# Low-rank product of the decay gate: high and low weight columns side by side in two passes

### What does this kernel compute?

```python
u = h @ W_in                                   # b_lr is 16 of its columns
log_a = jax.nn.log_sigmoid((b_lr @ b_gate_up) + b_gate_bias) / 16.0
o_b = gla_chunked(b_q, b_k, b_v, log_a)        # recurrence over tokens, needs log_a from its start
```

### What was edited?

The 16 low-rank weight columns and their 16 low rests now lie side by side as 32 columns of one weight tile. Each of 16 pairs of a block and a half of the tokens takes two matmuls, with hH and hL, in place of three; the result has 32 rows, the high weights' part and the low weights' part apart. Low by low is thereby computed too. The gate weights are loaded twice, one copy under the other, so that the next product, over 33 rows in place of 17, adds the two parts. The raw weights are loaded into the right half of the tile, and there is one small load more.

```diff
-        gup_sb = at("gup_sb", [RANK + 1, B_QK], F32, 201)
-        wlr_sb = at("wlr_sb", [P, KD, RANK], F32, 202)
-        wlrL = at("wlrL", [P, KD, RANK], F32R, 202)
-        wlrH = at("wlrH", [P, KD, RANK], F32R, 202.5)
+        gup_sb = at("gup_sb", [2 * RANK + 1, B_QK], F32, 201)
+        wlr_sb = at("wlr_sb", [P, KD, 2 * RANK], F32, 202)
+        wlrHL = at("wlrHL", [P, KD, 2 * RANK], F32R, 202)
...
-                    sp.dma_start(wlr_sb[:], wlr).then_inc(load_small, 16)
-                    sp.dma_start(gup_sb[0:RANK, :], gup).then_inc(load_small, 16)
-                    sp.dma_start(gup_sb[RANK:RANK + 1, :], gbias).then_inc(load_small, 16)
+                    sp.dma_start(wlr_sb[:, :, RANK:], wlr).then_inc(load_small, 16)
+                    for n in range(2):
+                        sp.dma_start(gup_sb[n * RANK:(n + 1) * RANK, :], gup).then_inc(load_small, 16)
+                    sp.dma_start(gup_sb[2 * RANK:2 * RANK + 1, :], gbias).then_inc(load_small, 16)
...
-            lrT = at("lrT", [RANK + 1, SEQ], F32, 172)
+            lrT = at("lrT", [2 * RANK + 1, SEQ], F32, 172)
...
-                            for m, (w, h) in enumerate(((wlrH, hH), (wlrH, hL), (wlrL, hH))):
-                                mm = pe.matmul(ps[0:RANK, 6 + half, :], w[:, k, :], h[:, k, toks],
-                                               start=(k == 0 and m == 0), stop=(k == KD - 1 and m == 2))
+                            for m, h in enumerate((hH, hL)):
+                                mm = pe.matmul(ps[0:2 * RANK, 6 + half, :], wlrHL[:, k, :], h[:, k, toks],
+                                               start=(k == 0 and m == 0), stop=(k == KD - 1 and m == 1))
...
-                    nc.scalar.copy(wlrH[:], wlr_sb[:]).then_inc(wlr_split, 1)
+                    nc.scalar.copy(wlrHL[:, :, 0:RANK], wlr_sb[:, :, RANK:]).then_inc(wlr_split, 1)
...
-                    nc.scalar.copy(lrT[0:RANK, :], ps[0:RANK, 6:8, :].rearrange("p b c -> p (b c)")).then_inc(lr_ready, 1)
+                    nc.scalar.copy(lrT[0:2 * RANK, :], ps[0:2 * RANK, 6:8, :].rearrange("p b c -> p (b c)")).then_inc(lr_ready, 1)
...
-                    nc.vector.tensor_tensor(wlrL[:], wlr_sb[:], wlrH[:].bitcast(F32), ALU.subtract).then_inc(wlr_split, 1)
+                    nc.vector.tensor_tensor(wlrHL[:, :, RANK:], wlr_sb[:, :, RANK:],
+                                            wlrHL[:, :, 0:RANK].bitcast(F32), ALU.subtract).then_inc(wlr_split, 1)
```

More of the change, by code:

```diff
@@ L1039, in _ @@
                 def _(act):
-                    act.wait_ge(load_small, 64 + 48)
+                    act.wait_ge(load_small, 64 + 64)
                     high_gates(act, 0)
-                    nc.scalar.copy(wlrH[:], wlr_sb[:]).then_inc(wlr_split, 1)
+                    nc.scalar.copy(wlrHL[:, :, 0:RANK], wlr_sb[:, :, RANK:]).then_inc(wlr_split, 1)
                     act.wait_ge(lr_psum, 1)
                     act.wait_ge(wlr_split, 3)
-                    nc.scalar.copy(lrT[0:RANK, :], ps[0:RANK, 6:8, :].rearrange("p b c -> p (b c)")).then_inc(lr_ready, 1)
+                    nc.scalar.copy(lrT[0:2 * RANK, :], ps[0:2 * RANK, 6:8, :].rearrange("p b c -> p (b c)")).then_inc(lr_ready, 1)
                     for p in range(B_PAIRS):
@@ L1539, in _ @@
                     project(1, 1)
-                    pe.wait_ge(load_small, 64 + 48 + 48)
+                    pe.wait_ge(load_small, 64 + 64 + 48)
                     transposes_h2(0, 0)
@@ L1660, in _ @@
                     low_tile(1, 1, KD + 2)
-                    dve.wait_ge(load_small, 64 + 48 + 48)
+                    dve.wait_ge(load_small, 64 + 64 + 48)
                     for u in range(2):
```

### What does the profiler show before the change?

One profiled execution on the slowest core, in us unless ns is written; L12 is line 12 of the kernel. 1 busy time (PEld: TensorE's weight loads), 2 busy tenths in 40 slices (PEclk: granted clock), 3 DMA queues, 4 the chain that ended last, 5 costly groups with the idle time before them and its releaser, 6 DMA issues. The chain is left out here.

```text
span 1381.1 us, 15433 instructions
## 1 busy us (share of the span) xinstructions
PE 1221.6 (88%) x6036; PEld 919.8 (67%) x6036; DVE 732.9 (53%) x1118; ACT 510.0 (37%) x714; POOL 109.4 (8%) x85
## 2 busy tenths in 40 slices
PE   5999998999998898889889998997399999999970
PEld 4888776776774575666668886886367676666640
DVE  4511225664654774376342224345577877777735
ACT  4512145455432424352331114331254544544510
POOL 0000000000000000000000000000213333223310
PEclk9999999999999999899999999997599999999995
DMA  5221400101001112111225213220859999999819
GB/s 198 77 99 46 116 20 31 49 4 45 1 1 61 31 47 77 61 39 43 80 83 205 84 38 137 92 76 31 325 196 359 349 360 351 345 348 351 327 39 365
DMA packets 51918, 192.93 MB, mean 140 GB/s; under 512 B 10226, under 2 KB 14595, under 8 KB 38275
## 3 DMA queue, kind: packets, MB, share of 16 engines
q1 hardware_dynamic: 40322, 166.74, 33.0%
q0 software_dynamic: 9216, 16.80, 3.4%
q10 hardware_dynamic: 2304, 8.39, 1.5%
HBM read 175.11 MB, written 33.55 MB: 151 GB/s over the span
## 5 line engine op out<-in xcount | busy, mean ns | idle before, releaser
L2079 DVE TENSOR_TENSOR wguL<-wgu,wguH 128x2048 fp32r<-128x2048 f32 x64 | 146.0, 2285 | 36.0 <-ACT wguH L2037 36.0
L2037 ACT CAST wguH<-wgu 128x2048 fp32r<-128x2048 f32 x64 | 118.8, 1904 | 54.9 <-DMA wgu<-in_w_up 35.3
L1862 PE MATMUL ps<-wdn,avT 128*128 128x512 f32 x256 | 117.2, 600 | 7.8 <-DVE avT L2090 7.6
L1977 PE MATMUL ps<-wguH,hgH 128*128 128x512 f32 x256 | 113.7, 444 | 4.7 <-DVE hgL L2085 4.7
L171 PE MATMUL ps<-hH,gwH 128*128 128x512 f32 x256 | 106.1, 415 | 10.7 <-ACT gs L201 9.5
L171 PE MATMUL ps<-hL,gwH 128*128 128x512 f32 x256 | 103.6, 405 | 0.0
L171 PE MATMUL ps<-hH,gwL 128*128 128x512 f32 x256 | 103.6, 405 | 0.0
L1977 PE MATMUL ps<-wguL,hgH 128*128 128x512 f32 x256 | 101.2, 395 | 0.0
L1977 PE MATMUL ps<-wguH,hgL 128*128 128x512 f32 x256 | 100.9, 394 | 0.0
L1912 POOL DMA_INDIRECT y_rows<-ys,row_id x32 | 68.5, 2140 | 208.9 <-DVE ys L2104 203.1
L1862 PEld LDWEIGHTS ps<-wdn,avT 128*128 128x128 f32 x256 | 46.1, 190 | 58.4 <-issue 45.9
(11 more groups left out here) (312 smaller groups left out, 2411.2 us busy)
## 6 DMA issues: line engine op xcount, KB each, us to landing
wgu<-in_w_gate SPq DMA_DIRECT2D x32, 1024.0 KB, 9.6
wgu<-in_w_up SPq DMA_DIRECT2D x32, 1024.0 KB, 18.8
wdn<-in_w_down SPq DMA_DIRECT2D x32, 1024.0 KB, 12.8
xin<-in_x SPq DMA_DIRECT2D x16, 512.0 KB, 3.5
gw<-in_wd SPq DMA_DIRECT2D x16, 512.0 KB, 3.8
w_raw<-in_wqk SPq DMA_DIRECT2D x6, 1024.0 KB, 5.7
wv_raw<-in_wv SPq DMA_DIRECT2D x2, 2048.0 KB, 8.5
gw<-in_wd SPq DMA_DIRECT2D x16, 256.0 KB, 4.3
```

The lines of the kernel that those rows point to most:

```text
L1862: mm = pe.matmul(ps[:, 5 + n, :], avT[u][:, c, :], wdn[w][:, c, n * HALF:(n + 1) * HALF], start=(c == 0), stop=(c == 1))
L1977: mm = pe.matmul(ps[:, 2 + u, :], x[u][:, k, :], m[:, :, k, :], start=(k == 0 and n == 0), stop=(k == KD - 1 and n == 2))
L2037: nc.scalar.copy(wguH[w % 2][:, :, ks, :], wgu[w][:, :, ks, :]).then_inc(wguH_ready, 1)
L2079: nc.vector.tensor_tensor(wguL[w][:, :, ks, :], wgu[w][:, :, ks, :], wguH[w % 2][:, :, ks, :].bitcast(F32), ALU.subtract).then_inc(wguL_re ...
```

### How fast was the old version?

| what | value |
|---|---|
| median of 3 runs | 1381.97 us (1379.41 to 1384.69) |
| profiled execution, its span | 1382.86 us, 1381.1 us |
| PE busy | 1221.6 us (88%), 6036 matmuls |
| DVE busy, ACT busy | 732.9 us (53%), 510.0 us (37%) |
| mean granted TensorE clock | 0.945 |

### Did it help?

The kernel needs nearly the same time, 0.37% less.

The median is 1377.37 us (1373.17 to 1380.94, 12 runs) against 1381.96 us (1379.41 to 1384.70, 12 runs) before. The ratio is 0.9963, with a 95% interval of 0.9950 to 0.9975: 3.5 to 6.9 us less, 4.6 us by the medians.

A forecast was written before the change was run, and what follows sets the result against it. The prediction took TensorE alone to set the pace at the low-rank product; 16 matmuls fewer at 0.23 us save 3.7 us, so 1381.97 - 3.7 = 1378.3 us, with a range of 1373.5 to 1384.0 us.

The forecast's parts named there:

- The saving was priced at the short step: Low-rank product on TensorE: 16 of 48 matmuls go, at 0.23 us each, 3.7 us less.
- the slow stretch at the start: Low-rank product: the first 12 matmuls stay at 0.42 us each, the other 20 take 0.23 us, 9.7 us together.
- The saving lies on the path: From the low-rank product on: ScalarE and the recurrence wait for it, so everything behind moves forward by 3.7 us.
- Nothing that was added costs time: Copy of 32 rows stays at 1.00 us, product over 33 rows at 2.02 us; loads were issued long before.
- ends after some 5 us however the work is cut: Start of the low-rank product: the lower granted clock ends after some 5 us of work, whatever the matmul count.
- The slower end that had been feared: Low-rank product: all 32 matmuls at 0.42 us, gate products lose 9.1 us, 1391 us; slower by over 0.5%: 0.04.

### Why was the prediction right, and where it was loose?

The main cause: 16 of 48 matmuls of the low-rank product are gone from a place where TensorE's work stands alone on the path. They cost 0.23 us each, 3.7 us together, and in the trace the product with the gate weights that follows (the gate product) starts at 440.04 in place of 443.69 us, 3.65 us earlier. With a third pass put back in the changed kernel the gain is gone (ratio to the kernel before 0.9999, 0.9989 to 1.0009). With one of the three passes left out of the old kernel, and nothing else changed, the ratio is 0.9971 (0.9960 to 0.9983), against 0.9963 (0.9950 to 0.9975) for the change.

- *The saving was priced at the short step, not at the mean.* Dividing the old product by 48 would have given 13.5 / 48 = 0.28 us each and 4.5 us. The forecast took the slow stretch at the start, 12 matmuls at a step of 0.42 us, to stay, and counted only matmuls at a step of 0.23 us as saved. The traces of the two kernels bear it out: 12 with the long step in both, and the 16 that went came out of the stretch with the short one. The medians cannot tell the two prices apart, as 3.7 and 4.5 us both lie within 3.5 to 6.9 us. With six passes over the weights (96 matmuls) the kernel took 7.9 to 11.9 us more than before for 48 matmuls more, 0.16 to 0.25 us each, which leaves room for 0.23 us and none for 0.28. The granted clock was 0.50 from 428.9 to 433.9 us in both traces, the lower of the levels 1.2 and 2.4 GHz, after 3.52 us in which TensorE had stood still, and 1.00 from 434.1 us to the end of the product. The Trainium skill, "TensorE: Matmul & The Clock Gate", section "Wait — 56ns, not 53.3ns?", gives 426.7 ns from start to start for 512 columns at the lower level; the trace agrees with 0.427 us, 5.12 us for 12 steps. For the higher level it gives 215.7 ns; here the step was 231 ns, and the measurement decides.
- *The saving lies on the path, and later stages neither swallow nor stretch it.* ScalarE waited for the product and copied it at once, and everything of the recurrence stood behind. With one pass the kernel took 1374.34 us, with two 1377.37, with three 1382.82 and with six 1392.32: 0.225 us for each matmul from 16 to 96, though the chain that ended last runs through weight loads of the expert stage (7% of the span after). Single steps of 16 matmuls scatter (3.0 and 5.5 us); over the 64 from two passes to six the gate product moved by 14.79 us and the kernel's time by 14.95 us. What is saved at the product arrives at the end.
- *Nothing that was added costs time that can be seen.* With the third pass put back and all else of the change kept, the ratio of 0.9999 leaves some 1.5 us to either side. The copy of 32 rows took 1.00 us like that of 16, and the gate product over 33 rows 2.02 us like that over 17. The same page of the Trainium skill, section "LDWEIGHTS (loading the stationary operand)", says that a weight load's time goes by its columns and not by its rows; the trace agrees: 16 loads of 17 rows and 16 of 33 rows each took 1.86 us in a row. The finer load of the low-rank weights raised the packets under 512 B between 150 and 200 us from 177 to 1217, and the next weight load was issued 0.64 us later (166.80 against 166.16 us), behind the second copy of the gate weights; the low-rank product began at 428.90 us as before, so both went unseen.
- *The clock stayed as forecast where the change acts, but that the slow stretch "ends after some 5 us however the work is cut" was too firm.* It took 5.1 us, 12 long steps, before and after and with six passes. In the old kernel without its low weights' pass it took 4.25 us, 10 long steps. With the third pass put back and with one pass alone, the product began 1.6 to 1.7 us later, its first two steps were short, and 8 long ones followed, 3.4 us. Four long steps more or less are 0.8 us of a single execution, so it is partly luck that the two traces compared show 12 each and that 3.65 us comes so near to the forecast. The slower end that had been feared, 1391 us with the clock staying low, did not come.
- *The size.* Forecast 1378.3 us, measured 1377.37; forecast gain 3.7 us, measured 4.6 us with an interval of 3.5 to 6.9. The missing 0.9 us is inside the interval, and its cause stays open. The two profiled spans differ by 9.6 us, but only 3.65 us of that arise at the change. Six profiled executions varied by 6.1 us between the gate product and the merge stage and by 4.1 us from there to the end, with no order by what was changed; over 10 us from the same point of the work, some 160 us behind the gate product's start, the granted clock was 0.83 before and 1.00 after.

### What carries over to other kernels?

In a split-precision product with a narrow weight block (here 16 columns, and 32 columns had the same step), put the high and low parts side by side, stream the other operand once for both, and let the next linear product add the halves through repeated weight rows. Price what is removed by the step of the matmuls that really go: here that was the short step of 0.23 us, as the slow stretch at the start (8 to 12 long steps in six traces) ended before half of the shorter product was done. When a change is worth 4 us in 1382, cut the traces at the places that the change acts on; the difference of two single spans would have said 9.6 us.

### What did the runs show of the hardware?

- With 16 weight columns a weight load took 94 to 95 ns at the higher clock and with 32 columns 107 to 108 ns; both hide behind a matmul step of 0.23 us. So twice the columns cost 13 ns of a load and nothing of the step.
- VectorE became late without becoming the limit: with one pass alone (16 matmuls) its first operation on the gate product started at 441.75 us, right behind the last of the constants that it sets up during the low-rank product, and 1.3 us after ScalarE's first result was there; the next VectorE step started at 443.98 us and had still waited 1.00 us for ScalarE's chain.
- With the same 3.52 us of idle time before it, the low-rank product had 12 matmuls with the long step in three profiled executions, 10 in one and 8 in two, with 16 to 96 matmuls and no order by their number. The Trainium skill, "TensorE: Matmul & The Clock Gate", section "What's actually happening", says that this count varies from run to run; these runs agree.
